# Gating the prompt and the sample columns of a state-space branch apart, with an earlier first outer product and squares added on VectorE

**Trace summary.** The page is one execution under the profiler, slowest core; times in us unless marked ns, Lnnn a source line. Parts: engine busy times, 40 slices in busy tenths (PEclk is TensorE's granted clock), DMA queues, the critical chain, the costliest instruction groups (busy, mean ns, idle before and its releaser), DMA issues.

```text
span 1434.9 us, 16509 instructions
## 1 busy us (share of the span) xinstructions
PE 1392.0 (97%) x6524; PEld 741.2 (52%) x6524; DVE 415.6 (29%) x1069; ACT 262.0 (18%) x583; POOL 29.6 (2%) x48
## 2 busy tenths in 40 slices
PE   9999999997999999999999999999999999999896
PEld 8888878886888543333333433333333333343232
DVE  3754355695511221120211211112112021121112
ACT  2113363494100310100101101011010010110003
POOL 1000001110000000000000000000000000000000
PEclk9999999999999999999999999999999999999998
DMA  9444428797676488999999999999999999999993
GB/s 242 144 146 129 139 89 250 251 383 249 220 235 271 169 351 362 428 427 427 429 427 428 428 425 428 428 427 428 427 425 428 429 427 427 429 427 428 428 427 157
DMA packets 105297, 488.65 MB, mean 341 GB/s; under 512 B 10019, under 2 KB 75771, under 8 KB 78295
## 3 DMA queue, kind: packets, MB, share of 16 engines
q1 hardware_dynamic: 94792, 460.47, 79.9%
q0 software_dynamic: 4224, 23.37, 4.5%
q10 hardware_dynamic: 6210, 3.77, 1.1%
HBM read 476.64 MB, written 11.19 MB: 340 GB/s over the span
## 4 chain that ended last, share of the span: by engine, by line
PE 81%; DMA 10%; ACT 4%; DVE 3%; issue 1%; ACTq 0%; POOL 0%; SPq 0%; POOLq 0%; DVEq 0%
PE bank L287 79%; DMA ring<-in_w_down 5%; DMA plain_conv<-in_w_down 5%; PE bank L834 2%; ACT ring L635 1%; DVE ring L1500 1%; DVE ring L1497 1%; DMA small<-y_dram 0%; ACT plain_conv L555 0%; ACT ring L584 0%; DVE plain_conv L1679 0%; ACT ring L579 0%; ACT ring L588 0%; ACT ring L581 0%; DVE plain_conv L1497 0%
## 5 line engine op out<-in xcount | busy, mean ns | idle before, releaser
L287 PE MATMUL bank<-ring,plain_conv 128*64 128x512 f32 x2304 | 520.7, 601 | 3.4 <-DMA ring<-in_w_down 3.4
L287 PEld LDWEIGHTS bank<-ring,plain_conv 128*64 128x64 f32 x2304 | 159.1, 138 | 323.1 <-issue 321.7
L287 PE MATMUL bank<-plain_conv 128*64 128x512 f32 (+5 forms) x1072 | 268.5, 525 | 5.7 <-issue 4.6
L287 PE MATMUL bank<-exn,ring 128*128 128x264 f32 (+1 forms) x1168 | 264.3, 387 | 4.2 <-ACT plain_conv L527 4.0
L287 PEld LDWEIGHTS bank<-exn,ring 128*128 128x128 f32 (+1 forms) x1168 | 219.1, 189 | 45.9 <-issue 6.8
L1623 DVE TENSOR_TENSOR xT<-xT,bank 128x264 f32<-128x264 f32 x128 | 54.9, 429 | 490.1 <-PE bank L287 489.1
L287 PEld LDWEIGHTS bank<-plain_conv 128*64 128x64 f32 (+3 forms) x1072 | 115.4, 159 | 101.5 <-issue 95.5
L287 PE MATMUL bank<-exn,plain_conv 128*64 128x512 f32 x384 | 114.7, 597 | 2.5 <-DMA plain_conv<-in_w_down 2.4
L728 ACT ACTIVATE plain_conv<-plain_conv 128x512 f32<-128x512 f32 x32 | 20.1, 630 | 380.5 <-DVE plain_conv L1628 380.5
L1628 DVE TENSOR_SCALAR plain_conv<-bank 128x512 f32<-128x512 f32 x32 | 22.0, 688 | 209.8 <-PE bank L287 209.8
L287 PE MATMUL bank<-ring 128*128 128x264 f32 (+3 forms) x520 | 80.3, 335 | 0.4 <-issue 0.3
(11 more groups left out here) (253 smaller groups left out, 664.3 us busy)
## 6 DMA issues: line engine op xcount, KB each, us to landing
ring<-in_w_gate_up SPq DMA_DIRECT2D x96, 2048.0 KB, 22.7
ring<-in_w_down SPq DMA_DIRECT2D x48, 2048.0 KB, 25.5
ring<-in_w_in SPq DMA_DIRECT2D x36, 1024.0 KB, 5.4
exn<-in_w_gate_up SPq DMA_DIRECT2D x15, 2048.0 KB, 24.7
plain_conv<-in_w_gate_up SPq DMA_DIRECT2D x15, 2048.0 KB, 25.5
exn<-in_w_down SPq DMA_DIRECT2D x8, 2048.0 KB, 26.5
plain_conv<-in_w_down SPq DMA_DIRECT2D x8, 2048.0 KB, 26.7
ring<-in_w_proj_b SPq DMA_DIRECT2D x8, 1024.0 KB, 9.2
```

Source lines behind the costliest of these rows:

```text
L287: return nc.tensor.matmul(out, w, x, start=start, stop=stop)
```

**Starting point.**

| | us |
|---|---|
| median of three runs | 1439.54 |
| lowest and highest | 1437.85, 1440.93 |
| the profiled execution's own time | 1437.05 |
| span of its trace | 1434.9 |
| TensorE busy, share of the span | 1392.0, 97% |
| VectorE, ScalarE busy | 415.6, 262.0 |

**Task.**

```python
# each of 8 sample tokens: state = exp(dt*A) * state + (dt*x) outer B;  y = state . C
y = y + d_skip.astype(jnp.float32)[:, None] * xh
y = y.reshape(b, L, D_INNER) * jax.nn.silu(z.astype(jnp.float32))
yg = y.reshape(b, L, SSD_GROUPS, D_INNER // SSD_GROUPS)
yg = yg * lax.rsqrt(jnp.mean(yg * yg, axis=-1, keepdims=True) + EPS)
y = (yg.reshape(b, L, D_INNER) * ssd_norm.astype(jnp.float32)).astype(u.dtype)
branch_b = y @ w_proj_b
merged = jax.nn.sigmoid(g_a) * branch_a + jax.nn.sigmoid(g_b) * branch_b
return merged @ w_out, ...
```

**Change tried.** The first outer product goes to another buffer (`ex_t`) and is written in four parts between the exponentials of the prompt's chunks. The prompt columns are gated, squared and summed over the four tiles of a group by themselves, and the sample columns once y is back; the sum over four tiles is made by VectorE, so that TensorE multiplies one tile of sums per group by ones. These sums stand behind six tiles of the first projection instead of five. Silu (one instruction instead of two) and Sigmoid stand later in ScalarE's order. The write of y is issued ahead of the last state's store.

```diff
-        outer = [... for o in (4096, 6144)]
+        outer = [v.rearrange("p (l n) -> p l n", n=NS) for v in (ex_t[:, :], arena(6144, 2048))]
# SyncE
-                        sp.wait_ge(S["yz_ready"], GROUPS)
+                        sp.wait_ge(S["yz_ready"], GROUPS + 1)
# GpSimd
             for i in range(TS):
                 pool.wait_ge(S["st_done"], i + 1)
+                if i == TS - 1:
+                    pool.wait_ge(S["y_step"], TS)
+                    nc.gpsimd.dma_start(y_dram.rearrange("(r l) b -> r l b", r=P), y_s).then_inc(S["ys_out"], 16)
                 nc.gpsimd.dma_start(states("out_9", i), st[i % 4]).then_inc(st_stored[i % 4], 16)
...
-            pool.wait_ge(S["y_step"], TS)
-            nc.gpsimd.dma_start(y_dram.rearrange("(r l) b -> r l b", r=P), y_s).then_inc(S["ys_out"], 16)
# ScalarE, between the chunks' exponentials
+                if 2 <= i < 6:
+                    act.wait_ge(bc_landed[0], 64)
+                    outer_rows(0, 4 * i - 8, 4)
...
             act.wait_ge(filled, index["y13"] + 1)
-            outer_product(0)
-            load_bc(1)
+            outer_product(1)
             first = 48 + FILLED
             take_tiles(first, first + 1)
-            outer_product(1)
+            load_bc(1)
             take_tiles(first + 1, first + 2)
-            act.wait_ge(S["acc_emptied"], 56)
-            nc.scalar.activation(plain[:, Z:Z + 8, :], ..., ACT.Silu).then_inc(S["z_silu"], 1)
+            outer_product(2)
             take_tiles(first + 2, first + 3)
-            outer_product(2)
-            take_tiles(first + 3, first + 4)
-            nc.scalar.activation(plain[:, Z + 8:Z + 16, :], ..., ACT.Silu).then_inc(S["z_silu"], 1)
-            take_tiles(first + 4, first + 5)
             outer_product(3)
             act.wait_ge(bc_landed[1], 64)
-            for i, n in ((4, 2), (5, 1), (6, 2), (7, 1)):
-                done = first + (5, 7, 8, 10)[i - 4]
+            for i, n in ((4, 2), (5, 2), (6, 1), (7, 2)):
+                done = first + (3, 5, 7, 8)[i - 4]
                 take_tiles(done, done + n)
                 outer_product(i)
-            take_tiles(first + 11, 72)
-            act.wait_ge(S["acc_emptied"], 72)
-            nc.scalar.activation(plain[:, GA:GA + 16, :], ..., ACT.Sigmoid).then_inc(S["ga_ready"], 1)
-            take_tiles(72, 76)
+            take_tiles(first + 10, 73)
+            act.wait_ge(S["acc_emptied"], 56)
+            nc.scalar.activation(plain[:, Z:Z + 16, :], ..., ACT.Silu).then_inc(S["z_silu"], 1)
+            take_tiles(73, 74)
+            def square_gated(tiles, cols, n):
+                act.wait_ge(S["yz_ready"], n)
+                nc.scalar.activation(plain[:, Z + tiles[0]:Z + tiles[1], cols], yT[:, tiles[0]:tiles[1], cols], ACT.Square).then_inc(S["ysq_ready"], 1)
             for g in range(GROUPS):
-                act.wait_ge(S["yz_ready"], g + 1)
-                nc.scalar.activation(plain[:, Z + 4 * g:Z + 4 * g + 4, :], yT[:, 4 * g:4 * g + 4, :], ACT.Square).then_inc(S["ysq_ready"], 1)
-            take_tiles(76, 77)
+                square_gated((4 * g, 4 * g + 4), slice(0, TP), g + 1)
+                if g % 2:
+                    take_tiles(74 + g // 2, 75 + g // 2)
+            square_gated((0, 16), slice(TP, NT), GROUPS + 1)
+            take_tiles(76, 78)
...
-            take_tiles(77, 80)
+            take_tiles(78, 80)
+            act.wait_ge(S["acc_emptied"], 72)
+            nc.scalar.activation(plain[:, GA:GA + 16, :], ..., ACT.Sigmoid).then_inc(S["ga_ready"], 1)
+            nc.scalar.activation(rms0[:, 0:1], ones[:, 0:1], ACT.Sqrt)
# TensorE
-            project(9, KT, lambda k: plain[:, GATE + k, :], 0, 0, 5)
+            project(9, KT, lambda k: plain[:, GATE + k, :], 0, 0, 6)
             for g in range(GROUPS):
-                pe.wait_ge(S["ysq_ready"], g + 1)
-                sum_squares(f"gn{g}", lambda k: plain[:, Z + 4 * g + k, :], 4, None, False)
-            project(9, KT, lambda k: plain[:, GATE + k, :], 0, 5, 8)
+                pe.wait_ge(S["ysum_ready"], GROUPS + 1)
+                b = open_bank(f"gn{g}")
+                mm(b[:, 0:NT], ones[:, :], rstd[:, g, :], True, True).then_inc(filled, 1)
+            project(9, KT, lambda k: plain[:, GATE + k, :], 0, 6, 8)
# VectorE, behind the scan
+            dve.wait_ge(S["z_silu"], 1)
+            def gate_tiles(tiles, cols): ...   # yT *= silu(z) on these tiles and columns, then yz_ready
+            def sum_group(g):
+                dve.wait_ge(S["ysq_ready"], g + 1)
+                done("ysum_ready", V.tensor_reduce(rstd[:, g, 0:TP], plain[:, Z + 4 * g:Z + 4 * g + 4, 0:TP].rearrange("p t n -> p n t"), AXX, ALU.add))
+            for g in range(GROUPS):
+                gate_tiles((4 * g, 4 * g + 4), slice(0, TP))
+            dve.wait_ge(S["ys_out"], 16)
+            for g in range(GROUPS):
+                sum_group(g)
             dve.wait_ge(S["ys_back"], 16)
             link(V.tensor_tensor(xds, xs_s, dskip.unsqueeze(2).to_broadcast([P, 16, TS]), ALU.mult))
             link(V.tensor_tensor(yT[:, :, TP:NT], xds, ys, ALU.add))
-            dve.wait_ge(S["z_silu"], 2)
-            for g in range(GROUPS):
-                w = slice(4 * g, 4 * g + 4)
-                done("yz_ready", V.tensor_tensor(yT[:, w, :], yT[:, w, :], plain[:, Z + 4 * g:Z + 4 * g + 4, :], ALU.mult))
+            gate_tiles((0, 16), slice(TP, NT))
+            dve.wait_ge(S["ysq_ready"], GROUPS + 1)
+            done("ysum_ready", V.tensor_reduce(rstd[:, :, TP:NT], plain[:, Z:Z + 16, TP:NT].rearrange("p (g t) n -> p g n t", g=GROUPS), AXX, ALU.add))
```

More of the change, by code:

```diff
@@ L150, in build @@
               for v in (conv_t[:, LX * NT:LX * NT + 2048], arena(0, 2048), arena(2048, 2048), arena(T0 + 4224, 2048))]
-        outer = [arena(o, 2048).rearrange("p (l n) -> p l n", n=NS) for o in (4096, 6144)]
+        outer = [v.rearrange("p (l n) -> p l n", n=NS) for v in (ex_t[:, :], arena(6144, 2048))]
         bc_rows = plain_t[:, GA * NT + 1024:GA * NT + 2048]
@@ L255, in build @@
             x_var x_diag xs_back xs_out xn_ready xt_filled xt_ready xw_ready y_copied y_final y_step y_stored ys_back ys_out
-            yrms_ready ysq_ready yz_ready z_silu""".split()
+            yrms_ready ysq_ready ysum_ready yz_ready z_silu""".split()
         S = {name: sem(name) for name in names}
@@ L628, in load_bc, with outer_rows @@
                     act.dma_start(bc[half][32 * g:32 * g + 32], src.unsqueeze(0).to_broadcast([32, 4, 2, NS])).then_inc(bc_landed[half], 16)
+            def outer_rows(i, l0, n):
+                for l in range(l0, l0 + n):
+                    ins = nc.scalar.activation(outer[i % 2][:, l, :], bc[i // 4][:, i % 4, 0], ACT.Copy, scale=x_s[:, l, i:i + 1])
+                if l0 + n == 16:
+                    ins.then_inc(S["outer_ready"], 1)
             def outer_product(i):
@@ L633, in outer_product @@
                     act.wait_ge(S["y_step"], i - 1)
-                for l in range(16):
-                    ins = nc.scalar.activation(outer[i % 2][:, l, :], bc[i // 4][:, i % 4, 0], ACT.Copy, scale=x_s[:, l, i:i + 1])
-                ins.then_inc(S["outer_ready"], 1)
+                outer_rows(i, 0, 16)
             act.wait_ge(S["bc_stored"], 16)
@@ L648, in _ @@
                     decay_between(i + 1)
+                if 2 <= i < 6:
+                    act.wait_ge(bc_landed[0], 64)
+                    outer_rows(0, 4 * i - 8, 4)
             for n in range(2):
                 act.wait_ge(S[f"fs_stored{n}"], 32)
-            act.wait_ge(bc_landed[0], 64)
             act.wait_ge(filled, index["y13"] + 1)
-            outer_product(0)
-            load_bc(1)
+            outer_product(1)
             first = 48 + FILLED
             take_tiles(first, first + 1)
-            outer_product(1)
+            load_bc(1)
@@ L658, in _ @@
             take_tiles(first + 1, first + 2)
-            act.wait_ge(S["acc_emptied"], 56)
-            nc.scalar.activation(plain[:, Z:Z + 8, :], plain[:, Z:Z + 8, :], ACT.Silu).then_inc(S["z_silu"], 1)
+            outer_product(2)
             take_tiles(first + 2, first + 3)
-            outer_product(2)
-            take_tiles(first + 3, first + 4)
-            nc.scalar.activation(plain[:, Z + 8:Z + 16, :], plain[:, Z + 8:Z + 16, :], ACT.Silu).then_inc(S["z_silu"], 1)
-            take_tiles(first + 4, first + 5)
@@ L666, in _ @@
             outer_product(3)
             act.wait_ge(bc_landed[1], 64)
-            for i, n in ((4, 2), (5, 1), (6, 2), (7, 1)):
-                done = first + (5, 7, 8, 10)[i - 4]
+            for i, n in ((4, 2), (5, 2), (6, 1), (7, 2)):
+                done = first + (3, 5, 7, 8)[i - 4]
                 take_tiles(done, done + n)
                 outer_product(i)
-            take_tiles(first + 11, 72)
-            act.wait_ge(S["acc_emptied"], 72)
-            nc.scalar.activation(plain[:, GA:GA + 16, :], plain[:, GA:GA + 16, :], ACT.Sigmoid).then_inc(S["ga_ready"], 1)
@@ L675, in _ @@
```

(29 more changed lines are left out.)

**Effect.** The kernel needs nearly the same time, 0.30% less.

| | before | after |
|---|---|---|
| median of seven runs, us | 1439.24 | 1434.93 |
| lowest and highest, us | 1436.51, 1440.93 | 1433.46, 1435.65 |
| the profiled execution's own time, us | 1437.05 | 1435.65 |
| span of its trace, us | 1434.9 | 1433.7 |

The ratio is 0.9970, with a 95% interval of 0.9958 to 0.9981: about 4.3 us off, where 12 were forecast.

What follows compares the result with a forecast made beforehand. The prediction took a chain ending in a stop of TensorE as the bound: with sums ending at 350, the second projection's first tile ends near 367.5 against 379.9, 12 us off, giving 1427.5 us, range 1424 to 1433.

Steps and rivals of the forecast that it cites:

- Stops like the 1.57 us one mostly go, and TensorE finishes six tiles (one more) at about 347 to 348.: First projection on TensorE: with Silu and Sigmoid behind the tile copies, short stops mostly vanish; six tiles done at 347 to 348.
- the scan ends at about 330: Scan on VectorE: its early first outer product removes a 3.87 us wait and two shorter ones; end near 330, from 336.2.
- hence y back near 344: Round trip of y after the scan: back near 344 us, against 349.8 before.
- y's way to DRAM and back sets the end: Chain before the sums: y, out at 336.55, returns at 349.8, 13.5 us later; gating and squares follow, and TensorE waits 6.76 us.
- late weights and a round trip of y of 27 us: Slower way: earlier scan makes first projection's weights late and doubles y's trip; about 1443 us; chance of slower 0.04.
- The group sums then need 8 pieces, about 1.8 us.: Group sums on TensorE, ahead of the second projection: 8 matmul pieces instead of 32, about 1.8 us.
- About 3 us of stop comes back: Second projection: VectorE's 16.9 us chain is covered only by two tiles (7.2 us) and the projection's first 6.8 us.
- the expert stage moves along one to one: Expert stage: its weight loads are released by TensorE, so it should move with the projection's 12 us gain.

**Why the time fell by 4 us and not by 12.**

The main cause is a stop of TensorE that the early first outer product brought with it. It starts the scan's 1 MB stores 3.6 us earlier (the first at 285.82 us instead of 289.39), into a stretch in which the transfers are already full. The load of the rows of B and C for sample tokens 5 to 8 then comes late, ScalarE waits for it with tile copies behind it, and TensorE stands still for 8.16 us. With the early outer product alone undone, and all else of the change kept, the same load was issued at the same time, landed within 6.5 us instead of 20.5, and the kernel took 1430.72 us, 0.9934 of the time before (0.9912 to 0.9956), against 1434.93 us and 0.9970 (0.9958 to 0.9981) with the whole change. The two intervals lie only just apart. Even so about 5 us of the forecast 12 stay away: in that kernel's trace TensorE still stopped for 1.58 and 1.90 us behind tile copies and then ran 1.6 us slower (112 records in 26.88 us against 25.31).

- **"Stops like the 1.57 us one mostly go, and TensorE finishes six tiles (one more) at about 347 to 348."** This is the step that failed: TensorE finished these six tiles of the first projection at 356.9 us. The small stops went (0.65, 0.57 and 1.57 us before, 2.8 us together), but a large one of the same kind, a tile copy held up on ScalarE, took their place. The rows of B and C for the last four sample tokens, 128 KB each in four transfers, took up to 20.5 us to land, where they had taken 9.4 at most; the prediction put ScalarE's wait for them at nothing, and gave no reason. ScalarE waited 8.17 us with two tile copies behind it; TensorE stopped for 8.16 us and then ran 2.0 us slower (112 records in 27.29 us against 25.31), with the granted clock at 0.50, the lower level, from 304 us until past 310. Of the forecast 12 us, these 10.1 went there (8.16 and 2.0), and 1.9 remain; the trace shows the second projection's second tile leaving 2.2 us earlier than before (385.03 against 387.23).
- **That the scan ends at about 330, "hence y back near 344".** Missed through the same load, but this cost no time by itself. The scan did start 3.6 us earlier, then lost 6.61 us and 3.81 us, and sent y at 340.9 us. It was back by 352 us, and VectorE, busy without a gap, came to the sample columns only at 356.35 us.
- **That y's way to DRAM and back sets the end.** True before the change, no longer after it. Then the sums' end is set by ScalarE's Silu, which comes after the copy of the first projection's first tile, and by 4.63 us of gating and 7.30 us of reductions on VectorE. In every variant with the change's order TensorE waited 1.2 us for the sums, whether y was sent at 330.3 or 340.9 us. So an earlier scan had nothing to give: with ScalarE's wait for B and C put behind the tile copies the scan still lost 5.9 us, TensorE waited no longer for the sums, and the kernel took 1433.07 us (0.9956, 0.9937 to 0.9975). In its trace the large stop was down to 2.96 and 0.98 us; the intervals of this kernel and of the whole change overlap, so what the large stop alone is worth in the kernel's time is not settled by it.
- **Late loads take each other's place.** With the B and C load issued ahead of the first store, the kernel took 1436.21 us: now the last weights of the input projection landed 26.5 and 27.2 us after their issue, in two executions, and TensorE stopped for 4.6 and 5.6 us. With the first store held back until B and C had landed, these landed within 6.6 us of their issue, and one run took 1431.17 us. With both, a state's load came late (12.0 us), TensorE stopped for 4.5 us, and it took 1433.13 us. The prediction had named late weights and a round trip of y of 27 us as its way to a slower end, with a chance of 0.04; in the changed kernel the round trip took 11 us at most, and the same full transfers ate most of the gain through another load.
- **How they come late.** From 296 to 308 us the states' queue moved 4.10 MB in 549 packets (7.5 KB each), the weights' queue 0.72 MB in 719 (1.0 KB each), and B and C 0.13 MB in 280 (0.48 KB each), at some 410 GB/s together. So the states had most of the bytes. With the early outer product undone, their first store was later, and in the same stretch they moved 3.42 MB in 467 packets and the weights 1.28 MB in 1272. That the larger packets are what gives the states their share is argued from these counts and not shown, as no run here changed a packet's size. The Trainium skill ("DMA: Bandwidth & Descriptors", section "Queues, rings and completion order") says that each DMA engine goes round the queues that have work and drains one packet of each, a packet holding several descriptors. The trace bears this out only in part: 549 and 719 packets are near each other, 467 and 1272 are not, and no run shows whether a packet in the profile's count is one of these.
- **"The group sums then need 8 pieces, about 1.8 us."** Right: 2.05 us against 9.38, and the stop ahead of them is 1.19 us against 6.76. These two bring 12.9 us. Add the 2.8 us of stops behind tile copies that went, take off the 10.1 us at 300 us and the 2.8 us at the second projection, and 2.7 us are left; the trace shows 2.2.
- **"About 3 us of stop comes back" at the second projection.** Right: two stops of 1.41 us, 2.8 together, while VectorE takes 1.80 us for each reciprocal and 1.71 us for four tiles.
- **That the expert stage moves along one to one.** Nearly: from the first addition of expert output to the end it takes 931.5 us in both traces. But that addition comes at 502.23 against 503.36, 1.1 us of the 2.2 having gone before, where 104 records took 26.51 us instead of 25.44, with a granted clock of 0.85 instead of 0.88 between 471 and 500 us; why was not followed. With the first outer product undone, the second projection's second tile leaves 6.95 us earlier than before the change and the first addition comes 7.2 us earlier; that execution ends 5.9 us earlier, so its experts lost 1.3 us again, and the median is 7.5 us lower.

**What to carry to other kernels.**

Before work is started earlier, list the transfers that it starts with it, and look at what the DMA engines move in that stretch: here, at some 400 GB/s, an earlier 1 MB store was paid for by whoever needed a load next. A change that shortens one arm of a join should be followed by asking which arm ends last now; here the sums moved to an arm that no longer contained y's round trip, and the part of the change that hastened y brought nothing and cost time. And a wait for an operand needed later shouldn't stand ahead of copies that are needed now.

**What the runs showed of the hardware.**

Small transfers came late beside large ones in another queue: 128 KB took up to 20.5 us to land, while the stores and loads of 1 MB states beside them took 8.2 to 9.2 us. Issued at the same time, with the first store 3.9 us later, the 128 KB took 6.5 us at most. The total rate was about 410 GB/s in the stretch of the stop; in the expert stage it reaches 427 to 429. The Trainium skill ("DMA: Bandwidth & Descriptors", section "Where 436 GB/s comes from") gives a ceiling of 435 GB/s for the core's DMA ports; the 427 to 429 GB/s of the trace lie just under it.

A stop of 8.16 us put TensorE's granted clock to 0.50, and one of 5.6 us was followed by 32 records in 9.92 us, where 7.3 is usual (323.82). A stop's length alone doesn't say whether it does so: with the first outer product undone, stops of 1.58 and 1.90 us close together were followed by 112 records in 26.88 us instead of 25.31, with 0.83 granted between 300 and 310 us, while with the first store held 32 records took the usual 7.36 us right behind a stop of 2.44 us.
